# Past probabilities and new values turned by VectorE in 32x32 blocks and regrouped through DRAM, in a two-layer decoder step

### Which function is being tuned?

```python
v = b_v.reshape(heads)                       # new values of this layer: an output, too
k_all = jnp.concatenate([past_k, k], axis=1)
v_all = jnp.concatenate([past_v, v], axis=1)
...
s = jnp.einsum('bthd,bhtjsd->bhtjs', qc, kg).astype(jnp.float32) * scale
s = jnp.where(ok, s, MASK_VALUE)             # best past blocks and the own block
p = jax.nn.softmax(s.reshape(s.shape[:3] + (-1,)), axis=-1).reshape(s.shape)
return jnp.einsum('bhtjs,bhtjsd->bthd', p.astype(vg.dtype), vg)
...
return merged @ w_o, k, v, v_n
```

### What does the change do?

Past probabilities: VectorE transposes all 32x32 blocks of `S[:, G]` in place in one instruction; the block columns are beforehand written in another order (`S_by_rows`). The result is stored to a DRAM scratch, and four DMAs bring it to the rows of `PT`. New values: ScalarE writes them in block order into `work` (`values_out`), VectorE turns the blocks in place, one DMA stores them as the output, and four DMAs read `vrows` back from that output. The columns of the value weights and the output are put in another order on the host. Both kinds of transposes on TensorE and their copies out of PSUM go; the transposes of the new tokens' own probabilities stay (`pTn`).

```diff
 # TensorE
-            rows(f"vr0.{L}", work, 0)
-            rows(f"vr1.{L}", work, 1)
...
-            claim(f"vr2.{L}")
-            for c in range(4):
-                mm = pe.matmul(bk(f"vr2.{L}")[32 * c:32 * c + 32, 0:P], work[:, c, SEQ:T], ident, start=True, stop=True)
...
-            probs_T(L, 0, "a", 0)
-            probs_T(L, 0, "b", 1)
             w_in_half(21)
-            probs_T(L, 0, "n", 2)
+            probs_T(L, 0)
...
+            pe.wait_ge(v_moved, 64 * (L + 1))
...
+                    pe.wait_ge(past_moved, 64 * (2 * L + G + 1))
+                value_quad(L, Q_V + n, PT_by_seq[:, :, j, :], f"oG{G}.{L}", j == 0, j == 7)
 # ScalarE
+            def values_out(i, s):
+                done(i)
+                tiles[s] += 1
+                for c in range(2):
+                    act.activation(v_blocks[:, :, :, 2 * s + c].rearrange("p j t m -> p t j m"),
+                                   res[:, 2 * s + c, 0:SEQ].rearrange("p (t j m) -> p t j m", t=2, j=4), ACT.Copy)
+                act.activation(v_new_T[:, 2 * s:2 * s + 2, :], res[:, 2 * s:2 * s + 2, SEQ:T], ACT.Copy).then_inc(evac[s], 1)
...
-            past_probs(L, 0, "a")
-            past_probs(L, 0, "b")
 # VectorE
-                blk = S[:, G, 512 * half:512 * half + 512]
-                dve.tensor_scalar(blk, bk(nm), SC_MOBA, None, ALU.mult).then_inc(emptied_of(nm), 1)
+                blk = S_by_rows[G][:, :, 4 * half:4 * half + 4, :].rearrange("p r j k -> p j r k")
+                dve.tensor_reduce(col(16 + 20 * G + 2 * half, 2), bk(nm).rearrange("p (b k) -> p b k", b=2), AX.X, ALU.add)
+                dve.tensor_scalar(blk, bk(nm).rearrange("p (j r k) -> p j r k", j=4, r=4), SC_MOBA, None, ALU.mult)\
...
+            def turn_blocks(G):
+                dve.wait_ge(s_exp, 2 * L + G + 1)
+                dve.transpose(S[:, G, 0:PAST], S[:, G, 0:PAST]).then_inc(past_turned, 1)
...
+            dve.transpose(vnew[:], work_flat[:, 1024:1152])
+            dve.transpose(work_flat[:, 0:1024], work_flat[:, 0:1024]).then_inc(v_turned, 1)
 # SyncE
+        def move_blocks(L, G):
+            sp.wait_ge(past_stored, 16 * (2 * L + G + 1))
+            if G:
+                sp.wait_ge(quad_used, QUADS * L + Q_V + 8)
+            for r in range(4):
+                sp.dma_start(PT_by_seq[32 * r:32 * r + 32].rearrange("k e j m -> k e (j m)"),
+                             past_rows[G].rearrange("(e k) (r m) -> r k e m", e=4, r=4)[r]).then_inc(past_moved, 16)
+        def store_blocks(L, G):
+            sp.wait_ge(past_turned, 2 * L + G + 1)
+            if L:
+                sp.wait_ge(past_moved, 64 * (2 * L + G - 1))
+            sp.dma_start(past_rows[G], S[:, G, 0:PAST]).then_inc(past_stored, 16)
...
                 load(b + n)
+                if n == U_SLOT + 13:
+                    sp.wait_ge(v_turned, L + 1)
+                    sp.dma_start(A["new_v_p"][L], work_flat[:, 0:1024]).then_inc(v_stored, 16)
+                if n == U_SLOT + 15:
+                    sp.wait_ge(v_stored, 16 * (L + 1))
+                    for r in range(4):
+                        sp.dma_start(vrows[32 * r:32 * r + 32].rearrange("k i t m -> k i (t m)"),
+                                     A["new_v_p"][L].rearrange("(i k) (j m) -> j k i m", i=4, j=4)[r]).then_inc(v_moved, 16)
+                if n == U_GA + 3:
+                    store_blocks(L, 0)
+                if n == U_GA + 5:
+                    move_blocks(L, 0)
+                if n == step_unit(19) + NR - 1:
+                    store_blocks(L, 1)
+                if n == step_unit(20) + NR - 1:
+                    move_blocks(L, 1)
 # GpSimd, ahead of the key pages from page buffer W on
-            for t in range(3):
-                pool.wait_ge(*empty(f"vr{t}.{L}"))
-            pool.dma_start(A["new_v_p"][L].rearrange("(t p) f -> p t f", p=P), vrows[:]).then_inc(out_v, 16)
+            pool.wait_ge(v_turned, L + 1)
+            pool.wait_ge(v_stored, 16 * (L + 1))
             pool.dma_start(A["new_v_s"][L], vnew[:]).then_inc(out_v, 16)
```

More of the change, by code:

```diff
@@ L26 @@
 GATE0 = 3072
+VALUE0 = 2048
 MEM = 256
@@ L227, in layer @@
         u = [("rs1", 0)] if L == 0 else []
-        u += [("kS0", 0), ("vr0", 2), ("vr1", 3), ("kS1", 1),
-              ("vr2", 2), ("newS", 2), ("nT", 2), ("kS2", 0), ("ln1", 3), ("ln2", 3), ("pTa0", 2), ("pTb0", 3),
-              ("pTn0", 1), ("kS3", 1), ("vn0", 2), ("vn1", 3), ("sgu01", 3)]
+        u += [("kS0", 0), ("kS1", 1), ("newS", 2), ("nT", 2), ("kS2", 0), ("ln1", 3), ("ln2", 3), ("pTn0", 1), ("kS3", 1), ("vn0", 2), ("vn1", 3), ("sgu01", 3)]
         for n in range(HEADS + 2):
@@ L241, in layer @@
             u += [(f"PT{n - 1}", 1)] if 1 <= n <= HEADS else []
-        u += [("pTa1", 0), ("pTb1", 1), ("pTn1", 2), ("oT0", 0), ("oG1", 3), ("oT1", 0)]
+        u += [("pTn1", 2), ("oT0", 0), ("oG1", 3), ("oT1", 0)]
         return [(f"{n}.{L}", b) for n, b in u]
@@ L322, in build @@
     vrows_at = base[0]
-    vrows = sb("v_rows", [P, 2, 512])
+    vrows = sb("v_rows", [P, 4, 2, P])
     vnew = sb("v_new_by_pair", [P, P])
@@ L355, in build @@
     new_PT = [PT[:, 8, :], new_PT1[:]]
+    past_rows = nc.dram_tensor("past_probs_rows", (2, P, PAST), F32, kind="Internal").ap()
+    work_flat = work[:].rearrange("p k t -> p (k t)")
+    v_blocks = work_flat[:, 0:1024].rearrange("p (j t c m) -> p j t c m", j=4, t=2, c=4)
+    v_new_T = work_flat[:, 1024:1152].rearrange("p (c m) -> p c m", c=4)
+    PT_by_seq = PT[:, 0:8, :].rearrange("p j m -> p (j m)").rearrange("p (e j m) -> p e j m", e=4, j=8)
+    S_by_rows = [S[:, g, 0:PAST].rearrange("p (r j k) -> p r j k", r=4, j=8) for g in range(2)]
     PB = 2048
@@ L411, in build @@
     xg_ready, last_chunk = sem("x_gain_ready"), sem("last_tile_first_chunk")
+    past_turned, past_moved = sem("past_probs_blocks_turned"), sem("past_probs_blocks_moved")
+    past_stored = sem("past_probs_blocks_stored")
+    v_turned, v_stored, v_moved = sem("values_turned"), sem("values_stored"), sem("value_rows_moved")
     p_max, p_exp, p_nrm = sem("row_max"), sem("probs_exp"), sem("probs_normal")
@@ L604, in value_quad @@
             for e in range(4):
-                mm = pe.matmul(bk(name)[32 * e:32 * e + 32, :], probs[:, 32 * e:32 * e + 32], page[b][e][:],
+                mm = pe.matmul(bk(name)[32 * e:32 * e + 32, :], probs[:, e, :], page[b][e][:],
                                start=begin, stop=end)
@@ L640, in mix @@
             w_in_half(12)
-            pe.wait_ge(evac[0], RES * L + RES_FFN + RES_MEM + 3)
-            pe.wait_ge(evac[1], RES * L + RES_FFN + RES_MEM + 3)
-            rows(f"vr0.{L}", work, 0)
-            rows(f"vr1.{L}", work, 1)
             w_in_half(13)
@@ L647, in mix @@
             w_in_half(15)
-            claim(f"vr2.{L}")
-            for c in range(4):
-                mm = pe.matmul(bk(f"vr2.{L}")[32 * c:32 * c + 32, 0:P], work[:, c, SEQ:T], ident, start=True, stop=True)
-            mm.then_inc(filled_of(f"vr2.{L}"), 1)
             for i in range(4, 8):
@@ L672, in mix @@
             w_in_half(20)
-            pe.wait_ge(s_exp, 2 * L + 1)
-            probs_T(L, 0, "a", 0)
-            probs_T(L, 0, "b", 1)
             w_in_half(21)
-            probs_T(L, 0, "n", 2)
+            probs_T(L, 0)
             pe.wait_ge(vn_ready, L + 1)
@@ L700, in mix, with probs_T @@
             gates(L, spatial)
[L702 to L710, removed]
+        def probs_T(L, G):
+            pe.wait_ge(new_scaled, 2 * L + G + 1)
+            transposes(f"pTn{G}.{L}", [S[:, G, PAST:PAST + P]], [bk(f"pTn{G}.{L}")[:, 0:P]])
         def branch(j):
@@ L751, in pair_out @@
                     for i in range(2):
-                        mm = pe.matmul(bk(nm)[HD * i:HD * i + HD, t * P:SEQ], vrows[:, t, (n + i) * HD:(n + i + 1) * HD],
+                        mm = pe.matmul(bk(nm)[HD * i:HD * i + HD, t * P:SEQ], vrows[:, n // 2, t, i * HD:(i + 1) * HD],
                                        ptp[turn_of(n + i)][:, 2 * t:2 + t, :], start=t == 0, stop=t == 1)
@@ L763, in mem_out @@
                 mm.then_inc(filled_of(nm), 1)
-            for t in range(3):
-                drained(f"vr{t}.{L}")
+            pe.wait_ge(v_moved, 64 * (L + 1))
             def values(n):
@@ L770, in values @@
                     claim(f"oG{G}.{L}")
-                    for part in "ab":
-                        drained(f"pT{part}{G}.{L}")
-                value_quad(L, Q_V + n, PT[:, j, :], f"oG{G}.{L}", j == 0, j == 7)
+                    pe.wait_ge(past_moved, 64 * (2 * L + G + 1))
+                value_quad(L, Q_V + n, PT_by_seq[:, :, j, :], f"oG{G}.{L}", j == 0, j == 7)
             def turned_out(G):
@@ L779, in turned_out @@
                 drained(f"pTn{G}.{L}")
+                pe.wait_ge(v_turned, L + 1)
                 pe.matmul(bk(nm)[:, 0:P], vnew[:], new_PT[G], start=True, stop=False)
@@ L812, in gates @@
                     for t in range(2):
```

(64 more changed lines are left out.)

### Where does the old version spend its time?

How to read it: one execution, slowest core, us unless ns; L and a number is a source line. 1 busy time by engine, 2 the same in 40 slices (tenths; PEclk the granted TensorE clock), 3 DMA queues, 4 the chain that set the end, 5 groups by cost and what they waited for, 6 DMA issues and landing times. The chain is left out here.

```text
span 1481.2 us, 28612 instructions
## 1 busy us (share of the span) xinstructions
PE 1470.8 (99%) x11982; PEld 1416.8 (96%) x11982; DVE 908.4 (61%) x1216; ACT 700.4 (47%) x924; POOL 114.4 (8%) x193
## 2 busy tenths in 40 slices
PE   9999999999999999999999999999999999999998
PEld 8999999999888999999999999999998889999998
DVE  7676446676754776654476664566676547755543
ACT  6554335456643454443453443444575435544442
POOL 0000001240022000000000000012300210000000
PEclk9999999999999999999999999999999999999999
DMA  7555659796697544455545556697966956444553
GB/s 249 189 180 191 188 169 327 260 350 236 213 374 277 171 164 164 164 164 159 170 165 169 180 185 193 206 309 264 373 242 204 384 197 194 169 158 170 154 167 96
DMA packets 107601, 316.15 MB, mean 213 GB/s; under 512 B 13712, under 2 KB 13968, under 8 KB 107344
## 3 DMA queue, kind: packets, MB, share of 16 engines
q1 hardware_dynamic: 94608, 273.46, 55.4%
q0 software_dynamic: 12576, 40.51, 7.6%
q10 hardware_dynamic: 288, 0.34, 0.1%
HBM read 306.14 MB, written 5.77 MB: 211 GB/s over the span
## 5 line engine op out<-in xcount | busy, mean ns | idle before, releaser
L1246 DVE TENSOR_TENSOR wlo<-wraw,whi 128x1024 fp32r<-128x1024 f32 (+2 forms) x445 | 511.7, 1155 | 481.7 <-ACT whi L898 480.1
L507 PE MATMUL res<-norm_hi,whi 128*128 128x288 f32 x2176 | 649.7, 299 | 1.4 <-DVE wlo L1369 0.4
L898 ACT ACTIVATE whi<-wraw 128x1024 fp32r<-128x1024 f32 (+2 forms) x445 | 438.9, 993 | 430.4 <-PE res L507 346.7
L507 PE MATMUL res<-norm_lo,whi 128*128 128x288 f32 x2176 | 641.9, 295 | 0.0
L507 PE MATMUL res<-norm_hi,wlo 128*128 128x288 f32 x2176 | 639.9, 294 | 0.0
L507 PEld LDWEIGHTS res<-norm_hi,whi 128*128 128x128 f32 x2176 | 407.8, 187 | 15.3 <-issue 9.4
L507 PEld LDWEIGHTS res<-norm_hi,wlo 128*128 128x128 f32 x2176 | 409.7, 188 | 0.0
L507 PEld LDWEIGHTS res<-norm_lo,whi 128*128 128x128 f32 x2176 | 408.6, 188 | 0.3
L507 PE MATMUL res<-h_hi,whi 128*128 128x288 f32 x1024 | 304.3, 297 | 0.8 <-DVE h_lo L1734 0.8
L507 PE MATMUL res<-h_lo,whi 128*128 128x288 f32 x1024 | 302.1, 295 | 0.0
L507 PE MATMUL res<-h_hi,wlo 128*128 128x288 f32 x1024 | 301.3, 294 | 0.0
(11 more groups left out here) (227 smaller groups left out, 1016.9 us busy)
## 6 DMA issues: line engine op xcount, KB each, us to landing
wraw<-in_ffn_w SPq DMA_DIRECT2D x239, 512.0 KB, 3.5
wraw<-in_w_in SPq DMA_DIRECT2D x96, 512.0 KB, 5.5
wraw<-in_ffn_w SPq DMA_DIRECT2D x32, 384.0 KB, 3.2
page_Q<-in_cache_k POOLq DMA_DIRECT2D x48, 256.0 KB, 7.8
page_Q<-in_cache_k SPq DMA_DIRECT2D x40, 256.0 KB, 5.9
page_Q<-in_cache_v SPq DMA_DIRECT2D x40, 256.0 KB, 5.5
wraw<-in_w_mem_kv SPq DMA_DIRECT2D x16, 512.0 KB, 3.5
page_Q<-in_cache_v POOLq DMA_DIRECT2D x32, 256.0 KB, 6.6
```

The lines of the kernel that those rows point to most:

```text
L507: mm = pe.matmul(res[:, 2 * s + c, 0:n], w_, m_, start=begin and k == 0 and j == 0, stop=end and k == kh - 1 and j == 2)
L898: act.activation(whi[n % NH][:, 0:kh, :], wraw[n % NR][:, 0:kh, :], ACT.Copy).then_inc(hi_done, 1)
L1246: dve.tensor_tensor(wlo[n % NR][:, 0:kh, :], wraw[n % NR][:, 0:kh, :], whi[n % NH][:, 0:kh, :].bitcast(F32), ALU.subtract).then_inc(lo_don ...
```

### How long did it take before?

| what | before |
|---|---|
| time, median of 3 runs | 1482.95 us (1482.04 to 1483.36) |
| the profiled execution's own time | 1482.88 us |
| its span on the core | 1481.2 us |
| TensorE matmul busy | 1470.8 us (99%) |
| VectorE busy | 908.4 us (61%) |
| ScalarE busy | 700.4 us (47%) |
| DMA, mean over the span | 213 GB/s, 316.15 MB |
| a 512 KB load of w_in, issue to landing | 5.5 us (median) |
| TensorE's largest wait | 1.7 us, once, at the start |

### Faster or slower?

New time over old: 1.0106, so slower.

The kernel became slower: 1498.65 us (median of 5, 1497.27 to 1500.44) against 1482.95 us (1482.04 to 1483.36). The ratio is 1.0106 with a 95% interval of 1.0095 to 1.0117, 15.7 us more.

What follows compares the result with a forecast made beforehand. TensorE, busy 1470.8 of 1481.2 us, was taken as the bound; 1482.95 less 5.8 us removed gave 1477.1, plus 0.4 for small waits 1477.5 us, range 1475.3 to 1481.5 in 8 cases of 10.

Steps and rivals of the forecast that it cites:

- small waits: TensorE waiting on what the new route adds beside it: 0.4 us taken off the gain, moving 1477.1 to 1477.5 us.
- should be absorbed: SyncE's weight queue: loads issued 16 us ahead, against 5.5 us landing and about 2 us splitting, tolerate a 5 us hold.
- a 512 KB store that lands in 5.8 us: Price for SyncE's added stores and reloads of 512 KB, in the queue that brings the weights.
- The prediction's 5.5 us for a weight to land: SyncE's weight loads: landing time set, with about 2 us of splitting, against issue 16 us ahead.
- The way named for a slower end: Store before key page, 5.8 then 7.5 us; second group's two trips 3 us late per layer: 12 us waits, 1489 us; slower 0.08.
- The gain: TensorE, both layers: 4.7 us of transposes, 0.9 us of new-value matmuls, 0.2 us of change-over; 5.8 us off 1482.95.
- the prediction's prices: TensorE work removed: 0.099 us per transpose, 0.9 us for the 16 new-value matmul instructions over both layers.

### Why was the prediction wrong?

**The main cause.** The change made the second group's probabilities travel to DRAM and back just before TensorE multiplies them with value pages, and TensorE waited for that reload: 6.5 and 7.4 us idle in the two layers, and about 2.2 us more behind each at half the clock, 18.6 us together. In each layer the last part of the reload landed 0.1 us before the waiting product started. It was shown from two sides. With only that group put back on TensorE the kernel took 1483.3 us, as before the change (1483.4 beside it). With its turn, store and reload all kept, but the reload sent to a buffer that nobody reads and TensorE transposing the group itself, it took 1483.5 us. So it was the wait for the rows that made the kernel slower than before, and not the added bytes or SyncE's held queue.

**The step that failed** is the one that sized what the trips cost TensorE: the prediction took 0.4 us "for small waits" off, because a weight load is issued 16 us ahead and a hold of 5 us on that queue "should be absorbed". It asked only about the queue, but the rows themselves were on the path: their trip, from the turn at 441.35 us to the product at 458.58, had no term in the sum. Its nearest price was a 512 KB store that lands in 5.8 us; no row of before has such a reload. In the kernel after, the reload's DMAs landed in 2.5 to 3.4 us each for the first group, where no value pages come, and in 5.4 to 9.7 us for the second, where they do. The kernel before already had this on record, unread: over 442 to 452 us its DMA engines had a share of 1.03 and moved 394 to 396 GB/s, while the mean over the span is 213.

For the weights the 0.4 us was too small as well, though less so. Trips that no product waited for made the kernel no slower than before, but the gain was gone. The prediction's 5.5 us for a weight to land was a median over the span: the gates' first weights, issued at 324.75 us in the kernel before, landed 14.3 us later, so the 16 us left no room for a hold of 5 us there.

**The way named for a slower end was half right.** It saw that this group's store and reload come one behind the other just before use and put 3 us of waits in each layer on it; the waits were 6.5 and 7.4 us, and the half clock behind them was not in it. Its other half, a page of keys that must wait for the store of the values, did not come: the products of that page's keys, at 317.6 us, met no wait, and one of 0.5 us before the next product is the largest near it.

**Starting sooner did not mend it.** With the turn 9.5 us earlier and the reload 5.5 us earlier the product started 0.85 us earlier and the kernel took 1496.5 us; the reload's DMAs landed more slowly then, in 7.9 to 13.0 us. With the value pages held back too until the reload had landed, it took 1486.3 us, and the waits of both layers together shrank from 11.3 to 2.9 us in the executions profiled; the slowest reload DMA still took 7.8 and 9.6 us. With the pages left and the reload in 4 KB pieces instead of 1 KB, 1493.6 us. So the pages beside it account for most of the wait and for about half of the reload's slowness. What makes the rest, the size of its pieces, its cut into 32 rows per DMA or the weights in the same queue, stays open: the run that was to try the cut, with 128 rows per DMA, was slower still, 1504.4 us, for a reason that no run isolates.

**The gain was sized about right, and then lost.** The prediction had 5.8 us. With all these transposes left out and nothing in their place the kernel before took 1478.8 us, 4.65 us less (2.8 to 6.2 by the interval). But with the values and the first group on the new route, and only the second group on TensorE, nothing was left of the 4.1 us that the prediction's prices give for the two. The lead that TensorE has after the transposes is lost around the gates' first weights: they were split at 339.1 us before, at 339.4 us in that kernel, and at 337.0 us where the turns were left out without a replacement. In that kernel SyncE took 4.39 us instead of 2.79 to issue the page loads ahead of these weights, and issued the weights no earlier than before. At that point only the values' store and reload had gone through its queue, so it was most likely their trip that took what TensorE saved in layer 0; that link is argued from these rows, not isolated.

### What carries over to other kernels?

Before work is moved from a busy engine to a trip through DRAM, read the DMA share of the very stretch, not its mean over the span: here that stretch moved 394 to 396 GB/s at a share of 1.03, where the mean over the span was 213 GB/s, and a reload whose DMAs land in 2.5 to 3.4 us each where the share was 0.30 to 0.82 (341 to 347 us in layer 0) took 5.4 to 9.7 us each there. Then ask who reads the result first and when: the same trip, at the same place in the program, cost nothing when nobody waited for it and 18.6 us when TensorE did. That a queue can absorb a delay says nothing of a result that somebody waits for.

### What did the hardware show unexpectedly?

- After 6.5 us of idle TensorE the granted clock was 0.50 (1.2 GHz) from 458 to 462 us, where it had been 1.00 from 448 to 452, and eight value products took 1.93 us instead of 1.06. A wait thus cost a third more than its length: 8.9 us for one of 6.5.
- Two queues at work shared about by pieces: in 7 us 561 pieces of SyncE's queue, 404 of them the reload's 1 KB, beside 467 of GpSimd's. The reload got a fifth of the bytes.
- How a DMA is cut can matter with the bytes the same: the same 512 pieces of 1 KB, cut by sequence into four DMAs over 128 rows, took 7.72 us to issue instead of 1.75, and the waits were 17.6 us instead of 11.3.
- VectorE turns 32x32 blocks of 128 x 1024 float32 in 1.24 us; that part of the change was cheap.
